# The first loads of a two-layer decoder trunk: one buffer filled by four packed transfers, and 14 spin products for 24

## The edit

The gains, the first chunk's columns and x come from one new DRAM tensor, `first`, whose row for a partition holds 56 gains and then four pieces of 1552 numbers: the 2 x 264 weight columns of two feature tiles, and their 2 x 512 tokens of x. One SBUF buffer `start_in` takes it (in the place of `x_win`; `w_first` is gone). The lists change so:

- SP: four transfers instead of six; the first brings the gains too. The copy of the gains to their lasting place is issued after chunk 3. Chunk 4 waits for nothing any more.
- DVE: `scale_first` is done per transfer (two feature tiles, 528 columns), ahead of that transfer's low parts and additions; PE waits for it per transfer as well.
- PE: 14 spin products instead of 24.
- POOL: the copy of x to `h` is done in four pieces, one per transfer, and ahead of the power instead of after the mask's cast; DVE waits for it before the first `q_pair` / `k_pair`, which lie in the memory of `start_in`.
- ACT takes its gains from `start_in`, and waits for their lasting copy before the first mask.

```diff
@@ raw_before
-    for k in range(n - 1, -1, -1):
+    for k in range(n - 1, 0, -1):
@@ hybrid_trunk
-    w_first = at("w_first", [P, KT, FCW], F32, RAW_KB[3])
-    x_win = at("x_win", [P, KT, SEQ], F32, 141)
+    start_in = at("start_in", [P, N_GAINS + 4 * N_FIRST], F32, 141)
+    def first_w(kt):
+        c = N_GAINS + kt // 2 * N_FIRST + kt % 2 * FCW
+        return start_in[:, c:c + FCW]
+    def first_x(kt):
+        c = N_GAINS + kt // 2 * N_FIRST + 2 * FCW + kt % 2 * SEQ
+        return start_in[:, c:c + SEQ]
@@ SP
-            sp.dma_start(w_first[:, :, :], t["w_first"]).then_inc(w0_in, 16)
-            sp.dma_start(gains[:, :], t["gains"]).then_inc(gains_in, 16)
-            load_x(0)
-            load_x(1)
-            load_x(2)
-            load_x(3)
+            def load_first(i):
+                cols = slice(N_GAINS + i * N_FIRST if i else 0, N_GAINS + (i + 1) * N_FIRST)
+                sp.dma_start(start_in[:, cols], t["first"][:, cols]).then_inc(x_in[i], 16)
+            for i in range(4):
+                load_first(i)
             load(1)
             load(2)
             load(3)
+            sp.dma_start(gains[:, :], t["first"][:, 0:N_GAINS]).then_inc(gains_in, 16)
@@ POOL
+            for i in range(4):
+                pool.wait_ge(x_in[i], 16)
+                ins = pool.tensor_copy(h[:, 2 * i:2 * i + 2, :], windows[:, i, :, SEQ - KEPT:SEQ])
+            ins.then_inc(kept_done, 1)
             factor(0)
@@
-            pool.tensor_copy(h[:, :, :], x_win[:, :, SEQ - KEPT:SEQ]).then_inc(kept_done, 1)
@@ ACT
-            act.wait_ge(gains_in, 16)
             for kt in range(KT):
                 act.wait_ge(x_in[kt // 2], 16)
-                act.activation(xw_hi[:, kt, :], x_win[:, kt, :], ACT.Copy, scale=gains[:, kt:kt + 1]).then_inc(x_hi_done, 1)
+                act.activation(xw_hi[:, kt, :], first_x(kt), ACT.Copy, scale=start_in[:, kt:kt + 1]).then_inc(x_hi_done, 1)
@@
+            act.wait_ge(gains_in, 16)
             act.wait_ge(mask_in[0], 16)
@@ DVE
-            def scale_first(half):
-                kts = slice(4 * half, 4 * half + 4)
-                w = w_first[:, kts, :]
-                g = gains[:, kts].rearrange("q (k a) -> q k a", a=1).broadcast_to([P, 4, FCW])
+            def scale_first(i):
+                dve.wait_ge(x_in[i], 16)
+                c = N_GAINS + i * N_FIRST
+                w = start_in[:, c:c + 2 * FCW].rearrange("q (k n) -> q k n", k=2)
+                g = start_in[:, 2 * i:2 * i + 2].rearrange("q (k a) -> q k a", a=1).broadcast_to([P, 2, FCW])
                 dve.tensor_tensor(w, w, g, ALU.mult).then_inc(w0_scaled, 1)
@@
-            dve.wait_ge(gains_in, 16)
-            dve.wait_ge(w0_in, 16)
-            scale_first(0)
-            scale_first(1)
             for i in range(4):
+                scale_first(i)
                 window_low(2 * i)
                 window_low(2 * i + 1)
@@ PE
-                for k in range(24):
+                for k in range(14):
                     pe.matmul(ps[:, 2, 0:P], ones[:, :], ones[:, :], start=True, stop=True)
@@
-                    pe.wait_ge(w0_scaled, kt // 4 + 1)
+                    pe.wait_ge(w0_scaled, kt // 2 + 1)
```

More of the change, by code:

```diff
@@ L138, in raw_count @@
     return sum(raw_slot(k) == raw_slot(n) for k in range(1, n + 1))
+N_GAINS, N_FIRST = 7 * KT, 2 * FCW + 2 * SEQ
 def hybrid_trunk(nc, t):
@@ L292, in hybrid_trunk @@
         x_in = [sem(f"x_in_{i}") for i in range(4)]
-        w0_in, w0_scaled = sem("w0_in"), sem("w0_scaled")
+        w0_scaled = sem("w0_scaled")
         w1_half = sem("w1_half")
@@ L703, in _ @@
             act.preload_act_table_set("natural_log_exp_and_others")
-            act.wait_ge(gains_in, 16)
             for kt in range(KT):
                 act.wait_ge(x_in[kt // 2], 16)
-                act.activation(xw_hi[:, kt, :], x_win[:, kt, :], ACT.Copy, scale=gains[:, kt:kt + 1]).then_inc(x_hi_done, 1)
-                act.activation(sq_win[:, kt, :], x_win[:, kt, :], ACT.Square).then_inc(sq_win_done, 1)
+                act.activation(xw_hi[:, kt, :], first_x(kt), ACT.Copy, scale=start_in[:, kt:kt + 1]).then_inc(x_hi_done, 1)
+                act.activation(sq_win[:, kt, :], first_x(kt), ACT.Square).then_inc(sq_win_done, 1)
             split_hi(1)
@@ L1022, in keep_qk @@
             def keep_qk(g, j):
+                if g == 0:
+                    dve.wait_ge(kept_done, 1)
                 slot, bank = (2 * g + j // 2) % 4, piece_bank("qk", g, j)
@@ L1050, in window_low @@
                 dve.wait_ge(x_hi_done, kt + 1)
-                dve.scalar_tensor_tensor(out=xw_lo[:, kt, :], in0=x_win[:, kt, :], scalar=gains[:, kt:kt + 1],
+                dve.scalar_tensor_tensor(out=xw_lo[:, kt, :], in0=first_x(kt), scalar=start_in[:, kt:kt + 1],
                                          in1=xw_hi[:, kt, :].bitcast(F32), op0=ALU.mult, op1=ALU.subtract).then_inc(x_lo_done, 1)
-            dve.wait_ge(gains_in, 16)
-            dve.wait_ge(w0_in, 16)
-            scale_first(0)
-            scale_first(1)
             for i in range(4):
+                scale_first(i)
                 window_low(2 * i)
@@ L1075, in rope_angles @@
             def rope_angles():
+                dve.wait_ge(gains_in, 16)
                 dve.wait_ge(pos_in, 16)
@@ L1510, in project_first_v @@
                         square_sums(0)
-                    pe.wait_ge(w0_scaled, kt // 4 + 1)
+                    pe.wait_ge(w0_scaled, kt // 2 + 1)
                     pe.wait_ge(x_in[kt // 2], 16)
                     for b in range(KB_):
-                        ins = pe.matmul(ps[:, piece_bank("v", 0, b), 0:FCW], x_win[:, kt, b * P:(b + 1) * P], w_first[:, kt, :],
+                        ins = pe.matmul(ps[:, piece_bank("v", 0, b), 0:FCW], first_x(kt)[:, b * P:(b + 1) * P], first_w(kt),
                                         start=kt == 0, stop=kt == KT - 1)
@@ L2047 @@
     freq = np.float32(THETA) ** (-np.arange(HALF, dtype=np.float32) / np.float32(HALF))
-    shared = {"w": weight_stream(a), "w_first": first_chunk(a),
-              "gains": np.ascontiguousarray(np.concatenate([g.reshape(KT, P) for g in norms]).T),
+    shared = {"w": weight_stream(a),
               "inv_freq": np.tile(freq.astype(np.float32), NKV).reshape(P, 1),
@@ L2052 @@
               "sinks": np.ascontiguousarray(np.repeat(a["od_sinks"].reshape(NHEADS // 2, 2).T, OWN, axis=0))}
+    gains = np.ascontiguousarray(np.concatenate([g.reshape(KT, P) for g in norms]).T)
+    w_first = first_chunk(a).reshape(P, 4, 2 * FCW)
     maps = []
@@ L2055 @@
         m = dict(shared, **masks(core))
-        m["x"] = features_first(window(a["x"][0], core, SEQ))
+        x = features_first(window(a["x"][0], core, SEQ)).reshape(P, 4, 2 * SEQ)
+        m["first"] = np.concatenate([gains, np.concatenate([w_first, x], axis=2).reshape(P, 4 * N_FIRST)], axis=1)
         m["pos"] = np.tile(window(a["positions"][0], core, KEPT), (P, 1))
```

3 lines of the change are left out of this document (1 added, 2 removed).

## What the kernel has to compute

```
def reference(x, p, positions, norm_mix, norm_ffn, ...):
    h = x
    for i in range(2):
        hn = _rmsnorm(h, norm_mix[i])          # x * rsqrt(mean(x*x) + eps) * gain
        if i == 0:
            proj = hn @ ev_w_in[0]             # 1024 x (3*512 + 3*512 + 8)
            ...                                # forgetting attention, stick-breaking attention
            mix = concat(o_fox, o_sb) @ ev_w_out[0]
        else:
            ...                                # sliding-window attention with sinks, rotary
        h = h + mix
        h = h + _swiglu(_rmsnorm(h, norm_ffn[i]), w_gate[i], w_up[i], w_down[i])
        h = h + sigmoid(_rmsnorm(h, norm_ple[i]) @ ple_w_gate[i]) * (p[i] @ ple_w_proj[i])
    return _rmsnorm(h, norm_final)
```

## Where the time went without the edit

| | us |
|---|---|
| median of 3 runs | 500.17 (498.63 to 500.67) |
| the profiled execution | 501.33 |
| span of its slowest core, core 1 | 499.4 |
| spans of the other seven | 494.8 to 498.5 |

### Its profile

One profiled execution on the slowest core, in us unless ns is written; L12 is line 12 of the kernel. 1 busy time (PEld: TensorE's weight loads), 2 busy tenths in 40 slices (PEclk: granted clock), 3 DMA queues, 4 the chain that ended last, 5 costly groups with the idle time before them and its releaser, 6 DMA issues.

```text
span 499.4 us, 8973 instructions; the slowest of 8 cores (494.8 to 499.4 us)
## 1 busy us (share of the span) xinstructions
PE 483.4 (97%) x3678; PEld 418.7 (84%) x3678; DVE 265.6 (53%) x429; ACT 244.0 (49%) x435; POOL 102.2 (20%) x134
## 2 busy tenths in 40 slices
PE   5999999999999999999999999999999999999994
PEld 5887888888898899899999999999997667776363
DVE  1846834658645727789998886553311721111013
ACT  1956828635435547965765665342432452222032
POOL 1041001010000006235445533002651000111000
PEclk9899999999999999999999999999999999999997
DMA  8974460600510419997777757679996999999960
GB/s 200 336 220 161 131 208 1 238 15 1 198 55 2 167 45 301 322 383 267 286 254 249 250 187 253 243 256 318 338 347 245 293 332 335 339 339 337 345 223 22
DMA packets 18088, 112.94 MB, mean 226 GB/s; under 512 B 2416, under 2 KB 3440, under 8 KB 4992
## 3 DMA queue, kind: packets, MB, share of 16 engines
q1 hardware_dynamic: 18048, 112.37, 66.4%
HBM read 112.08 MB, written 0.28 MB: 225 GB/s over the span
## 4 chain that ended last, share of the span: by engine, by line
PE 87%; issue 3%; POOL 3%; DVE 2%; DMA 2%; ACT 2%; SPq 0%; POOLq 0%; DVEq 0%; ACTq 0%
PE ps L1602 21%; PE ps L1613 15%; PE ps L1603 9%; PE ps L1769 4%; PE ps L1514 3%; PE ps L1430 3%; PE ps L1429 3%; PE ps L1431 3%; PE ps L1440 3%; PE ps L1491 2%; PE ps L1441 2%; PE ps L1442 2%; PE ps L1590 2%; DMA x_win<-in_x 2%; PE ps L1549 2%
## 5 line engine op out<-in xcount | busy, mean ns | idle before, releaser
L991 DVE TENSOR_TENSOR w_lo<-w_raw,w_hi 128x1024 fp32r<-128x1024 f32 x96 | 131.5, 1408 | 23.4 <-ACT w_hi L677 23.4
L677 ACT ACTIVATE w_hi<-w_raw 128x1024 fp32r<-128x1024 f32 x96 | 96.0, 1050 | 23.4 <-PE ps L1603 17.1
L1602 PE MATMUL ps<-x_two,w_hi 128*128 128x384 f32 x352 | 101.1, 360 | 1.1 <-DVE x_two L999 0.7
L1603 PE MATMUL ps<-x_two,w_lo 128*128 128x192 f32 x352 | 88.1, 250 | 0.0
L1602 PEld LDWEIGHTS ps<-x_two,w_hi 128*128 128x128 f32 x352 | 66.1, 188 | 2.1 <-DVE x_two L999 1.2
L1603 PEld LDWEIGHTS ps<-x_two,w_lo 128*128 128x128 f32 x352 | 67.2, 191 | 0.0
L1613 PE MATMUL ps<-w_raw,x 128*64 128x256 f32 x432 | 51.9, 381 | 0.2 <-DVE x L1354 0.2
L1602 PE MATMUL ps<-hid_two,w_hi 128*128 128x384 f32 x176 | 50.1, 359 | 0.0
L1603 PE MATMUL ps<-hid_two,w_lo 128*128 128x192 f32 x176 | 44.1, 250 | 0.0
L1613 PEld LDWEIGHTS ps<-w_raw,x 128*64 128x64 f32 x432 | 29.7, 137 | 11.6 <-DVE x L1354 0.6
L910 ACT ACTIVATE y_nat<-ps 128x256 f32<-128x256 f32 x34 | 13.0, 382 | 49.0 <-PE ps L1613 49.0
(11 more groups left out here) (233 smaller groups left out, 898.9 us busy)
## 6 DMA issues: line engine op xcount, KB each, us to landing
w_raw<-in_w SPq DMA_DIRECT2D x101, 1024.0 KB, 10.0
x_win<-in_x SPq DMA_DIRECT2D x4, 512.0 KB, 11.9
f_keys<-forget_cumsum SPq DMA_DIRECT2D x8, 256.0 KB, 6.1
w_first<-in_w_first SPq DMA_DIRECT2D x1, 1056.0 KB, 6.8
out<-result SPq DMA_DIRECT2D x2, 128.0 KB, 1.8
sb_mask_f<-in_sb_mask SPq DMA_DIRECT2D x1, 192.0 KB, 18.4
fox_mask_f<-in_fox_mask SPq DMA_DIRECT2D x1, 192.0 KB, 18.1
ple_in<-in_p SPq DMA_DIRECT2D x1, 192.0 KB, 12.4
```

Of the source, the lines that this page charges most:

```text
L677: act.activation(w_hi[split_slot(n)][:, HALF_CHUNK[e]], w_raw[raw_slot(n)][:, HALF_CHUNK[e]], ACT.Copy).then_inc(w_hi_done, 1)
L991: ins = dve.tensor_tensor(w_lo[split_slot(n)][:, cs], w_raw[raw_slot(n)][:, cs], w_hi[split_slot(n)][:, cs].bitcast(F32), ALU.subtract)
L1602: pe.matmul(outp, w_hi[split_slot(n)][:, c0:c0 + P], both.rearrange("q e n -> q (e n)"), start=first and a == 0, stop=False, skip_group_ch ...
L1603: ins = pe.matmul(outp[:, 0:KEPT], w_lo[split_slot(n)][:, c0:c0 + P], both[:, 0, :], start=False, stop=last and a == len(kts) - 1, skip_gr ...
```

## Forecast, written ahead of the run

PE, busy 97%, bounds the span, so a microsecond won before chunk 1's key projection is won at the end. Core 0's span of 496.5 plus 1.9 outside gives 498.4, less 1.16 to the median: 497.2 us, range 495.0 to 499.4.

## Measured

About level: a run takes 0.39% less time than it did.

| us | before | after |
|---|---|---|
| median of 20 runs | 500.23 | 497.75 |
| profiled execution | 501.33 | 497.12 |
| its slowest core's span | 499.4 (core 1) | 495.0 (core 2) |
| mean of T over the 8 cores | 26.14 | 23.90 |
| latest T | 28.77 | 24.42 |

The ratio of the times is 0.9961, with a 95% interval of 0.9947 to 0.9975: a small gain, 0.4%. The profiled span fell by 4.4 us, the median by 2.5.

What follows compares the result with a forecast made beforehand.

Steps and rivals of the forecast that it cites:

- T: Start of chunk 1's key projection on PE (line 1429); forecast 25.6 us instead of 28.77 on core 1, 23.1 on core 0.
- Packet 0: First transfer, gains plus two feature tiles' weights and x, 804 KB; claimed to land at 6.3 to 7 us.
- Packet 1: Second transfer, completing 1580 KB; claimed to land at 12.3 us on core 1 and 9.8 on core 0.
- old L: Landing of the first transfer of x in the kernel before: 12.28 us on core 1, 9.8 on core 0.
- layout rival: x's slow first quarter owed to its own layout, so the second transfer lands at 9 to 10; time 496.6, chance 0.25.
- DVE's chain from packet 1: DVE's scaling, low parts and additions after the second transfer lands; last addition claimed at +10.4 us, key projection at +12.9.
- A: End of DVE's last addition ahead of chunk 1's key projection, which was claimed to follow by 2.48 us.
- POOL's copies: Four copies of x to `h`, 0.37 us each, delaying DVE's scaling; bounds 0 to 1.5 us, 0.4 taken.
- The clock: Rival: clock falls in PE's 2.4 us gap between first two transfers on core 1; price 1.5 us, time 498.5, chance 0.15.
- The spin: PE's 14 warm-up products end at 6.1 us, at latest 9; makes room and gains nothing alone.
- Core 0: Core with 3 us more in its later stages; claimed span 496.5 us instead of 498.2, now the slowest.
- Items at zero: Fewer issues ahead of chunk 1, later gains copy and mask, later mean and factor, earlier chunk 4: claimed to cost nothing.

Runs made afterwards that it cites:

- unpacked run: Changed kernel with gains, weight columns and x as nine separate transfers in the same order; spans of cores 0 and 1 501.4 us, against 499.9 packed.
- padded rows: Kernel before with x's DRAM rows padded from 16384 to 25056 bytes; mean span of four cores 496.2 us against 495.8 for the kernel before.

## Looking back

### Why the prediction came out as it did

The size was nearly right (497.2 forecast, 497.75 measured, inside 495.0 to 499.4), and that is partly luck: two misses of opposite sign made it so. The profiled execution was forecast at 498.4 and took 497.12, 1.3 us less. But 1.16 us were then taken off for the distance of the profiled execution from the median, where the new kernel's stood 0.63 below its median, so that the 0.63 had to be added: 1.8 us the other way.

- **What bounds the kernel: right.** Span minus T stayed 470 to 471, on all cores, and core 1's gain at T of 5.4 us came out at its end as 5.7.
- **Packet 0: right on the mean of the cores only.** 6.3 to 7 was said from core 1's rows, and core 1 had 5.58; the cores run from 5.47 to 7.62, with a mean of 6.5.
- **Packet 1: missed.** It ends the same bytes, "so I let it land at the old L", 12.3 on core 1. It landed at 9.66 there, and on no core later than 10.6. On the mean the gain is small (10.7 to 10.1); what shrank in this execution is the spread (9.5 to 12.3 before, 9.7 to 10.6 now). I had read one core's late landing as a property of the core. Cores trade such luck from run to run: the new kernel's latest P1 stood on core 5 in one run and on core 1 (11.16) in another.
- **Packet 3: missed, without effect.** 17.0 forecast for core 1, 15.4 measured; it waited for DVE either way.
- **The cause named in the layout rival: wrong.** Its landing (9 to 10) was the one that came, its reason did not: with x spaced like the packed rows nothing changed. The unpacked run shows where the earlier landing comes from, 1.2 us at P1 and 1.6 us at P0 from packing itself. The Trainium skill's rule on rows that don't start on a 256-byte boundary (DMA: Bandwidth & Descriptors, How a descriptor splits into AXI transactions), by which packed rows should have cost 0.1 us a packet by estimate, can't be confirmed here: x in rows of 25056 bytes, whose starts mostly lie off that boundary, landed at 10.5 against 10.7, and packed rows earlier than unpacked ones. A cost of 0.1 us would not show beside these differences.
- **DVE's chain from packet 1: right in its working.** A was to follow P1 by 10.4 without the copies, and took 10.51 on eight cores without them. It set T on all eight cores, as the sum had said, and not packet 0's chain. From A to T it took 2.70, not 2.48, as PE's wait lies ahead of the sums and they start 0.14 behind A (20.80 against 20.66).
- **POOL's copies: right in size on core 1, wrong in place.** 0.4 was taken "one copy ahead of DVE at packet 1". That copy cost nothing, since its 0.11 us on the first low part went into the wait for ACT (0.27 in place of 0.38). The later harm was on the additions of core 1, 0.18 and 0.30 us (1.59 and 1.71 against 1.41), together 0.48 of the 11.00 - 10.51. The price hung on who came first: on cores 4 and 6 the second copy started ahead of the scaling, which then took 1.01 us in place of 0.71 (rows below). And the copies weren't 0.37 each but 0.50 alone and 0.64 to 1.04 on core 1.
- **T on core 1:** 25.6 forecast, 23.36 measured. The chain with the measured landing gives 9.66 + 12.9 + 0.4 = 23.0. Of the missing 0.4, half lies ahead of A (11.00 against 10.4 + 0.4) and half behind it (2.70 against 2.48).
- **The clock: right not to be the likeliest.** A price of 1.5 us is what a short fall cost elsewhere (1.4 to 1.7 us). But the rival's kind of fall, in a gap between packets, was seen in none of these starts: every fall to the 1.2 GHz level in them followed the wait behind the spin. In the new kernel PE's gap ahead of packet 1 was 0.54 us on core 5 (rows below), which had the latest P1, 10.62, and the clock stayed at full. The second wait in the value products, expected on the slowest core, did not come on core 1 or 2.
- **The spin: right in sign.** It "makes room and gains nothing alone": in the new kernel 24 products cost 0.6 us of T, and in the old one 14 cost 1 to 1.6 us. The second was not foreseen in the prediction: the cost lies in the clock that falls.
- **Core 0: wrong in the profiled execution.** The forecast put core 0 at 496.5, "now the slowest", from T = 23.1 and 3 us that the start doesn't explain. T came at 24.18, as P1 landed at 10.07 there and not at 9.8, and A followed it by 11.4 us, not 10.8. The 3 us were absent (span minus T 470.6), and core 2 ended last at 495.0. In six executions of 18 core 0 did stand at 496.5 to 497.5. Carried as a thing that comes and goes, with the measured landings, it would put two thirds of the executions at 495.0 + 2.1 = 497.1 and a third near 499.
- **Items at zero:** the factor, the lasting gains and the masks held nobody up on the way to the scores, which start 10.29 us behind T against 10.21 before (POOL waited 3.21 us for the sliding-window mask on core 1, off the path). That 0.08 us is all that this stretch gave back. Chunk 4's earlier issue wasn't tried by itself.

DVE and POOL on core 4 after, the copy first:

```profile
10.09 0.66 POOL L557 COPY h<-start_in 128x384 f32<-128x384 f32 x1 [1.87 <-DMA start_in<-in_first]
10.31 1.01 DVE L1057 TENSOR_TENSOR start_in<-start_in 128x528 f32<-128x528 f32 x1
```

PE on core 5 after, with waits at two boundaries of packets:

```profile
7.01 3.83 PE L1529 MATMUL ps<-start_in 128*128 128x264 f32 x16
11.38 3.83 PE L1529 MATMUL ps<-start_in 128*128 128x264 f32 x16 [0.54 <-DVE start_in L1057]
15.56 5.61 PE L1529 MATMUL ps<-start_in 128*128 128x264 f32 x24 [0.36 <-DVE start_in L1057]
```

The chance of 0.6 for a gain over 0.5% was too high for what came, 0.39% with an interval of 0.25 to 0.53%. It had leaned on the profiled execution of before, whose slowest core had both a late landing and a fallen clock, and which stood 1.1 us above its own median; that is most of the way from 4.2 us of gain in the profiled execution to 2.5 us in the median.

### What to carry to other kernels

When the slowest core is slow by a late first landing, forecast the spread over the cores and not that core: count on the mean gain (here 2.2 us at T, and 1.9 to 2.5 us in the time) and treat the rest of the slowest core's 5.4 us as lost again to whatever stands second, here core 2, or a core 0 that is late in a third of the executions. Send what is needed together as one packed transfer, and shorten the warm-up only along with it: alone the short warm-up cost 1 us or more. Then look at what the first arrival now wakes: the vector engine had 3.27 us of work a packet against PE's 3.6, yet T waited for it, because the sums that need its last addition stood ahead of PE's last tile. A side copy of no haste and a reduction placed one tile too early took the next 0.6 to 1.0 us.

### What the runs showed of the hardware

- **Packing shortens the landing at equal bytes and order.** The same bytes in the same order landed 1.6 us (P0) and 1.2 us (P1) earlier as one transfer a packet than as two or three, on the mean of eight cores in one trace each, and the spans of cores 0 and 1 were 1.5 us shorter over eight and nine executions.
- **POOL beside DVE.** A copy of 384 columns took 0.50 us with DVE's two-input work elsewhere and 0.97 to 1.05 when it started just behind DVE's scaling. The scaling kept its 0.71 us then, and took 1.01 when a copy had started ahead of it. DVE's pairs of additions took 1.59 and 1.71 us in place of 1.41 where a copy fell into them. The Trainium skill (SBUF — State Buffer, Who interferes with whom) says that the one that issues first has the shared port and the other blocks. The traces agree in both directions: behind the scaling by 0.1 us the copy paid (0.97 against 0.50), and ahead of it by 0.2 us the scaling paid (1.01 against 0.71). Over the whole start each is sometimes first, so both lose.
- **PE's idle time and the clock.** Falls to the 1.2 GHz level followed waits behind the spin of 2.34 to 4.27 us on six cores (14 spin products in the kernel before), 2.04 (padded rows), 1.83 and 2.19 (unpacked, cores 3 and 6), and 3.28 and 2.03. None followed one of 1.17 or 1.80 (14 spin products, cores 4 and 6), nor the 1.85 of the earlier trace rows, nor the 1.65 between packets, nor one of 2.27 on core 4 of the unpacked kernel, whose clock stayed at 1.00 from 7 to 21 us. So the length of the wait alone doesn't decide it. A fall of 3.4 us cost 1.4 to 1.7 us, one of 6.8 us 2.5 to 2.9.
